# ScalarE and the sync engine share the issuing of expert weight transfers, from the second group of experts on

## What was changed

From the second group on, the transfer of unit n + 8 is issued by the engine that the kind of unit n names: if n belongs to a pair, ScalarE issues it, right behind `hidden_raw` of that pair; if n is a w2, the sync engine issues it behind its wait for m_unit. The order of units in the buffers, the buffers and the semaphores on which TensorE waits stay. ScalarE's transfers go through ScalarE's own hardware queue. In the first group the sync engine still issues everything, the transfers of the second group's units 0 to 7 among them.

So each group from the second on has 16 issues on ScalarE and 8 on the sync engine, and the last group, where only units 8 to 23 are left to load, 12 and 4. In all 160 transfers of 2 MB are concerned, 108 on ScalarE and 52 on the sync engine. Of the last group, the sync engine loads units 12, 15, 18 and 21 (behind 4, 7, 10 and 13), ScalarE the other twelve, the five pieces of units 22 and 23 among them.

```diff
+        def load_behind(eng, at, expert, order):
+
+            if at + KEEP < NM:
+                kind, e = order[at + KEEP]
+            else:
+                kind, e = MOE[at + KEEP - NM]
+                e += PER_GROUP
+            i = KEPT[at % KEEP]
+            if isinstance(expert, int):
+                for j, (w0, w1) in enumerate(PIECES.get(at + KEEP, [(0, SLOT)])):
+                    eng.dma_start(x_slot(i)[:, w0:w1], d[kind][expert + e][:, w0:w1]).then_inc(
+                        late_landed[LATE[at + KEEP, j]] if j else x_sem(i)[0], 16)
+            else:
+                eng.dma_start(x_slot(i), d[kind][bass.ds(expert + e, 1)].rearrange("a p n -> p (a n)")).then_inc(x_sem(i)[0], 16)
+
...
                 with sp.Fori(1, N_GROUPS - 1) as g:
                     here, expert = sp.snap(p * PASS + g * NM), sp.snap(g * PER_GROUP)
-                    for at in range(KEEP, NM):
-                        kind, e = MOE[at]
-                        sp.wait_ge(m_unit, here + (at - KEEP + 1))
-                        expert_load(KEPT[at % KEEP], kind, expert + e)
-                    for at in range(KEEP):
-                        kind, e = MOE[at]
-                        sp.wait_ge(m_unit, here + (NM + at - KEEP + 1))
-                        expert_load(KEPT[at], kind, expert + (PER_GROUP + e))
+                    for at, (kind, e) in enumerate(MOE):
+                        if kind == "w2":
+                            sp.wait_ge(m_unit, here + (at + 1))
+                            load_behind(sp, at, expert, MOE)
                 here = sp.snap(p * PASS + (N_GROUPS - 1) * NM)
...
+                for at, (kind, e) in enumerate(LAST_MOE[:NM - KEEP]):
+                    if kind == "w2":
+                        sp.wait_ge(m_unit, here + (at + 1))
+                        load_behind(sp, at, N_EXPERTS - PER_GROUP, LAST_MOE)
...
-            def group(was, final):
-                for at, (kind, e) in enumerate(LAST_MOE if final else MOE):
+            def group(was, first, final, expert):
+                order = LAST_MOE if final else MOE
+                for at, (kind, e) in enumerate(order):
                     if kind == "w3":
                         if e > 0:
                             hidden_silu(was, e - 1)
                         hidden_raw(was, at, e)
+                        if not first:
+                            for u in (at - 1, at):
+                                if not final or u + KEEP < NM:
+                                    load_behind(act, u, expert, order)
```

More of the change, by code:

```diff
@@ L873, in _ @@
                     here, expert = sp.snap(p * PASS + g * NM), sp.snap(g * PER_GROUP)
-                    for at in range(KEEP, NM):
-                        kind, e = MOE[at]
-                        sp.wait_ge(m_unit, here + (at - KEEP + 1))
-                        expert_load(KEPT[at % KEEP], kind, expert + e)
-                    for at in range(KEEP):
-                        kind, e = MOE[at]
-                        sp.wait_ge(m_unit, here + (NM + at - KEEP + 1))
-                        expert_load(KEPT[at], kind, expert + (PER_GROUP + e))
-                here = sp.snap(p * PASS + (N_GROUPS - 1) * NM)
[L883 to L892, removed]
+                    for at, (kind, e) in enumerate(MOE):
+                        if kind == "w2":
+                            sp.wait_ge(m_unit, here + (at + 1))
+                            load_behind(sp, at, expert, MOE)
+                here = sp.snap(p * PASS + (N_GROUPS - 1) * NM)
+                for at, (kind, e) in enumerate(LAST_MOE[:NM - KEEP]):
+                    if kind == "w2":
+                        sp.wait_ge(m_unit, here + (at + 1))
+                        load_behind(sp, at, N_EXPERTS - PER_GROUP, LAST_MOE)
                 with sp.If(p + 1 < passes):
@@ L2106, in _ @@
             with act.Fori(0, passes) as p:
-                group(counts(p, 0), False)
+                group(counts(p, 0), True, False, 0)
                 with act.Fori(1, N_GROUPS - 1) as g:
-                    group(counts(p, g), False)
+                    group(counts(p, g), False, False, act.snap(g * PER_GROUP))
                 was = counts(p, N_GROUPS - 1)
-                group(was, True)
+                group(was, False, True, N_EXPERTS - PER_GROUP)
                 with act.If(p + 1 < passes):
```

## The computation

```
N_GROUPS = 8; EXPERTS_PER_GROUP = 8; N_EXPERTS = 64; TOP_K = 2; D_EXPERT = 512
g_w, g_idx = lax.top_k(g_prob, 1)            # one group for each token
top_v, top_i = lax.top_k(e_sel, TOP_K)       # two experts of that group
def expert_block(args):
    xb, e = args
    return (jax.nn.silu(xb @ w1[e]) * (xb @ w3[e])) @ w2[e]
```

## The kernel as it stood

| | us |
|---|---|
| median of 3 runs | 1782.04 (1781.51 to 1782.35) |
| the profiled execution, its own time | 1785.18 |
| its span | 1783.3 |
| TensorE busy in the span | 1655.4 (93%) |
| VectorE busy | 716.5 (40%) |
| ScalarE busy | 480.6 (27%) |
| GpSimd busy | 126.6 (7%) |
| bytes moved by DMA | 544.23 MB, mean 305 GB/s |

### Its profile

How to read it: one execution, slowest core, us unless ns; L and a number is a source line. 1 busy time by engine, 2 the same in 40 slices (tenths; PEclk the granted TensorE clock), 3 DMA queues, 4 the chain that set the end, 5 groups by cost and what they waited for, 6 DMA issues and landing times.

```text
span 1783.3 us, 22094 instructions
## 1 busy us (share of the span) xinstructions
PE 1655.4 (93%) x8938; PEld 1034.5 (58%) x8938; DVE 716.5 (40%) x1118; ACT 480.6 (27%) x624; POOL 126.6 (7%) x142
## 2 busy tenths in 40 slices
PE   8999999999999999999999788898898998988987
PEld 7977888889888889988534232232232332322322
DVE  6788778789577786586201001010010010100101
ACT  5565454443333445543101000010010100100101
POOL 1255000000000001341000000000000000000000
PEclk9999999999999999999899999999998999998999
DMA  7521355554355455337899999999999999999996
GB/s 292 196 95 74 140 192 197 209 237 153 112 199 187 178 232 193 142 151 298 320 428 426 425 428 428 428 427 427 429 427 428 427 429 427 427 427 429 427 427 289
DMA packets 42542, 544.23 MB, mean 305 GB/s; under 512 B 4849, under 2 KB 4977, under 8 KB 7921
## 3 DMA queue, kind: packets, MB, share of 16 engines
q1 hardware_dynamic: 42480, 543.37, 74.2%
HBM read 542.30 MB, written 1.05 MB: 305 GB/s over the span
## 4 chain that ended last, share of the span: by engine, by line
PE 62%; DMA 23%; issue 2%; DVE 2%; ACT 1%; POOL 0%; POOLq 0%; SPq 0%; DVEq 0%; ACTq 0%
PE psum L1621 17%; DMA ring<-in_w 14%; DMA arena<-in_w 9%; PE psum L1130 9%; PE psum L1652 7%; PE psum L1147 7%; PE psum L960 5%; PE psum L1132 4%; PE psum L1011 2%; PE psum L1633 1%; PE psum L1519 1%; PE psum L1028 1%; PE psum L1552 1%; PE psum L1367 1%; PE psum L1663 1%
## 5 line engine op out<-in xcount | busy, mean ns | idle before, releaser
L1621 PE MATMUL psum<-arena,xnT 128*64 128x512 f32 x1088 | 419.1, 637 | 46.8 <-DMA ring<-in_w 24.5
L1621 PE MATMUL psum<-ring,xnT 128*64 128x512 f32 x960 | 384.5, 631 | 58.3 <-issue 20.7
L2744 DVE TENSOR_TENSOR arena<-psum,arena 128x256 f32<-128x256 f32 x64 | 27.2, 424 | 708.4 <-ACT arena L2081 708.4
L1130 PE MATMUL psum<-stream_r,arena_r 128*128 128x512 f32 x700 | 249.4, 399 | 0.4 <-DVE ring_r L2319 0.3
L1621 PEld LDWEIGHTS psum<-arena,xnT 128*64 128x64 f32 x1088 | 119.4, 145 | 196.0 <-issue 146.1
L1621 PEld LDWEIGHTS psum<-ring,xnT 128*64 128x64 f32 x960 | 108.4, 144 | 213.4 <-issue 161.3
L1132 PE MATMUL psum<-stream_r,ring_r 128*128 128x256 f32 x700 | 196.5, 281 | 0.0
L2081 ACT ACTIVATE arena<-psum 128x256 f32<-128x256 f32 x64 | 24.6, 384 | 528.6 <-PE psum L1633 528.6
L1856 ACT ACTIVATE arena_r<-ring 128x3072 fp32r<-128x3072 f32 x40 | 111.0, 2775 | 180.9 <-DMA ring<-in_ffn 180.9
L1130 PEld LDWEIGHTS psum<-stream_r,arena_r 128*128 128x128 f32 x700 | 131.5, 188 | 33.2 <-issue 1.0
L960 PE MATMUL psum<-stream_r,ring_r 128*128 128x256 f32 x776 | 142.8, 284 | 0.1
(11 more groups left out here) (361 smaller groups left out, 2051.8 us busy)
## 6 DMA issues: line engine op xcount, KB each, us to landing
ring<-in_w SPq DMA_DIRECT2D x97, 2048.0 KB, 27.9
arena<-in_w SPq DMA_DIRECT2D x91, 2048.0 KB, 29.0
ring<-in_ffn SPq DMA_DIRECT2D x44, 1536.0 KB, 6.6
ring<-in_w_in SPq DMA_DIRECT2D x8, 2048.0 KB, 7.8
ring<-in_out_w SPq DMA_DIRECT2D x7, 2048.0 KB, 7.9
ring<-in_in_w SPq DMA_DIRECT2D x6, 2048.0 KB, 11.0
ring<-in_l_in SPq DMA_DIRECT2D x8, 1536.0 KB, 9.2
ring<-in_proj SPq DMA_DIRECT2D x2, 2048.0 KB, 8.6
```

The lines of the kernel that those rows point to most:

```text
L1130: mm(gu[b % 2][m], u_hi[:, at:at + P], both_halves[:, :, k, :], start=(k == 0), stop=(k == KD - 1), skip_group_check=True)
L1621: last = mm(bank_h[side:side + CAP, :], xg[:, k, :], w[:, k * D_EXPERT:(k + 1) * D_EXPERT], start=(k == 0), stop=(k == KD - 1), skip_group ...
L2744: V.tensor_tensor(hT[:, e % 2, :, :], psum[:, T_BANK, :].rearrange("p (a b) -> p a b", a=NE)[:, :, CAP:2 * CAP], act_e[:, :, :], ALU.mult) ...
```

## Expected

The prediction took the stage as bound by DMA bytes at 428 GB/s. Its terms, 0 + 0 + 0 + 4.9 us for the end, added to the median 1782.04 gave 1786.9 us, range 1776 to 1796.

## On the chip

The kernel needs nearly the same time, 0.27% more.

| | us, median | lowest to highest | runs |
|---|---|---|---|
| before | 1781.78 | 1781.36 to 1782.35 | 7 |
| after | 1786.58 | 1785.03 to 1792.45 | 7 |

The ratio is 1.0027, with a 95% interval of 1.0017 to 1.0038: the changed kernel is **slower by 0.27%, 4.8 us**. The forecast was 1786.9.

A forecast was written before the change was run, and what follows sets the result against it.

The forecast's parts named there:

- Byte-bound stage, 4.90 us per unit: From the 21st slice on, DMA limits the stage: 428 GB/s, share 1.01, so 4.90 us per 2.097 MB unit.
- Issue time hidden: 0: ScalarE pays about 0.9 us per pair, 54 times, but its queued SiLU needs later TensorE work; cost 0.
- A second queue is served beside the first: Both queues move at half rate, so the sync engine's transfers land in 9.8 us instead of 29.
- No dry queue: 0: Standing transfers fall from about six to four and a half, yet DMA never runs out of work; cost 0.
- The end: +4.9 us: In the last group, unit 21 overtakes w3 of expert 7, which lands 4.9 us later, TensorE's 19.73 us following.
- TensorE ready, no term for the clock: 0: Before the last pairs, waits stay near 2 us, too short to count on a clock change; 0.
- The unknown rate: 0: Two queues might bring 17 us back or lose 26 us across 160 transfers; 0 was taken.
- Nothing changes: Queues served by age or in one line, landings stay at 29 us: 1782.0; chance 0.17.
- Faster: The second queue fills ends of the first's transfers: 1770 at full price, 1778 at half; chance 0.20.
- slower by the rate: Taking turns between queues costs rate: 1795 at 1%, 1813 at full price; within a rival of chance 0.15.
- The sub-case in which unit 21 comes last: Sync engine's queue gets under half, unit 21 delays the end some 6 us more: 1793; within chance 0.15.

The follow-up runs named there:

- swapped roles: Against the changed kernel, the sync engine issues behind used pairs and ScalarE behind used w2 (108 and 52 transfers); 1786.19 us, ratio 1.0023 to the kernel before.
- second overtaker: Against the changed kernel, the sync engine also issues unit 22 (w2 of expert 6, last group); 1792.97 us, ratio 1.0062 to the kernel before.

## Looking back

### Why the prediction was right

*Byte-bound stage, 4.90 us per unit.* Held: 428 GB/s in both, a share of 1.01 in both.

*Issue time hidden: 0.* Held, and shown by the runs with ScalarE issuing all (0.9994) and with six groups split (0.9998).

*A second queue is served beside the first.* Held. My evidence was thin (five packets of instructions), but the landing times settle it. The size was off: I put the short queue's landings near 10 us, and they are 13.8. The answers for the queues in two stretches after, behind an issue of the sync engine at 1361.07 us, show where the rest goes; first 1361.1 to 1365.1 us, then 1366 to 1373 us:

```profile
q10 hardware_dynamic: 101, 1.49, 87.7%
q1 hardware_dynamic: 15, 0.25, 14.4%
```

```profile
q1 hardware_dynamic: 99, 1.62, 54.4%
q10 hardware_dynamic: 96, 1.43, 47.9%
```

For the first 4 us hardly any of the new transfer moves; from then on the two queues share by half. It is as if 4 us of standing work still went ahead, and then twice 4.90 us followed, 13.8 us together. Two more transfers look the same, one of this trace issued at 1214.9 us and one of the run with swapped roles, issued by ScalarE at 1217.9 us: 0.20 and 0.23 MB in their first 4 us, then half. The miss cost nothing, since unit 21 was early by far: issued at 1728.48 us, landed 14.7 us later, used from 1763.34 us. The Trainium skill, page "DMA: Bandwidth & Descriptors", section "Queues, rings and completion order", has the turns between queues by packets. The second stretch agrees (1.62 against 1.43 MB in 7 us), the first one does not (0.25 against 1.49 MB).

*No dry queue: 0.* Held; in the page after, all slices from the 21st up to the last one are at 425 to 429 GB/s.

*The end: +4.9 us.* Held in size and place. TensorE's work behind the last transfer grew by 5.0 us, 19.73 us of it behind w3 of expert 7 as before; one transfer put back in order removes it; one more out of order adds another 4.9, and, in the profile of that run, a slow first half of the last pair on top. The waits also split as forecast: between 1000 and 1740 us TensorE waited 8 times and 9.7 us in all for the weights of a w2 product, before never. The sum for the profiled execution came out too high (span 1788.2 forecast, 1784.4 measured), since it started from an execution whose transfers ended 4 us later than those of the others; for the median, from which its 3.1 us had been taken off, it was right.

*TensorE ready, no term for the clock: 0.* The value held, but its reason is wrong, so this was luck. I took a wait near 2 us as too short to matter, and the earlier trace rows themselves have a first half of 5.35 us behind a wait of 2.06 us. In the changed kernel the last two pairs waited 2.55 and 2.00 us and their first halves took 3.65 us; with all 160 issued by ScalarE a wait of 1.93 us was followed by 5.35 us. Such a half in the last pair would have put 1.7 us on the forecast, still inside its range.

*The unknown rate: 0.* Held, 428 GB/s. The prediction had it between 17 us back and 26 us lost and chose 0 by the share of 1.01; the trace of before, with one queue, could not settle it, and the runs did.

*The rivals.* "Nothing changes" fell with the landing times. "Faster" and "slower by the rate" fell with 428 GB/s, whichever engine had the short queue. The sub-case in which unit 21 comes last did not occur: in the changed kernel it had landed 12 us before w3 of expert 7. The Trainium skill, page "DMA: Bandwidth & Descriptors", section "Rules for kernel authors", has the rule that spreading transfers over issuing engines brings no bandwidth. This trace agrees (428 and 428 GB/s).

*Left open.* The changed kernel's times spread more (1785.03 to 1792.45 in 7 runs) than those of the kernel before beside them (1781.36 to 1782.35). On the chips of the experiments the kernel before spread up to 1787.45 itself, so I make no cause of it.

### What to carry to other kernels

In this stage, bound by bytes, a second issuing engine moved no more of them (428 GB/s with one queue and with two); it only changed the order in which they landed. Read that order against the last wait for data: count the transfers behind the one that sets the end, since each that was let past cost one whole transfer, 4.9 us. Work of TensorE that is moved ahead of that landing gives time only until the next wait. Transfers that are needed in a strict order belong in one queue, at least for the last few.

### What the runs showed of the hardware

- Two hardware queues with standing work shared the engines by half (1.62 and 1.43 MB in 7 us), and the total rate over 740 us stayed at 428 GB/s.
- A transfer issued into an empty queue beside a full one hardly moved for about 4 us (0.20 to 0.25 MB in three of them) and then at half rate: 13.8 us to landing, with either engine as the owner of the short queue (13.7 to 13.8). Why these 4 us, no run here tells apart.
- One issue took 0.333 us on the sync engine and 0.339 us on ScalarE (medians, 1200 to 1300 us), and 160 of them on ScalarE, beside its activations, cost nothing that can be told (0.9994).
- The first half of a pair took 3.65 us behind some waits for weights and over 5 us behind others: 5.35 us after 1.93 us (all 160 by ScalarE), 5.35 after 2.06, 5.35 after 2.60 (roles swapped, pair of expert 6), 5.02 and 5.22 after 3.42 and 4.05 (second overtaker), but 3.65 after 2.00 and 2.55 (changed kernel) and after 2.82 (all by ScalarE). So the length of the wait alone does not tell which it will be; what does, no run here shows.
